# V kept in two scratch copies, each in the order of one dilation, and loaded with one transfer per dilation and head pair

## What was changed

The scratch becomes two: `vscr4` holds a sequence's V in the order of dilation 4, `vscr1` in the order of dilation 1, so that both are read as rows of 128 partitions. Each tile of V is stored twice, once into each. `V4s` and `V1s` are each loaded with one transfer instead of 16; `V16` is loaded with 4 transfers from `vscr4` instead of one. The first load of a batch waits for what uses the SBUF it writes and for the stores of V, and no longer for the last transposes and copies of q and k; the load of `bdw` and the loads of pair 1, behind it, wait for the last write of the normalised q.

```diff
-    vscr = nc.dram_tensor("vscr", [2, S, 768], BF16).ap()
+    vscr4 = nc.dram_tensor("vscr4", [2, S, 768], BF16).ap()
+    vscr1 = nc.dram_tensor("vscr1", [2, S, 768], BF16).ap()
...
+        def v_places_free(q, b):
+            n = (b + 1) * NT
+            q.wait_ge(T.a_sq, n)
+            q.wait_ge(T.v_t1, n)
+            q.wait_ge(T.g_hb, n)
+            q.wait_ge(T.p_hT, n)
+            q.wait_ge(T.p_in, 5 * n)
+            for s in range(2):
+                q.wait_ge(T.d_vout[s], 256 * (b + 1))
...
             def store_v(g):
...
-                e.dma_start(out=vscr[g // NT % 2, SLOT[i] * 128:(SLOT[i] + 1) * 128, :],
-                            in_=v_sb[g % 2][:].rearrange("p a e -> p (a e)")).then_inc(T.d_vout[g % 2], 16)
+                v = v_sb[g % 2][:].rearrange("p a e -> p (a e)")
+                for scr, j in ((vscr4, 4), (vscr1, 16)):
+                    o = scr[g // NT % 2].rearrange("(j s u) e -> s j u e", j=j, s=NT)
+                    e.dma_start(out=o[SLOT[i]], in_=v).then_inc(T.d_vout[g % 2], 16)
...
             def load_V16(b, hp):
                 q.wait_ge(T.p_pv, 2 * ((b * 8 + 2 * hp - 1) * 10 + 2))
-                e.dma_start(out=V16[:], in_=vscr[b % 2, :, hp * 192:(hp + 1) * 192].rearrange("(s u) e -> u s e", u=128)
-                            ).then_inc(T.d_V16, 16)
+                src = vscr4[b % 2, :, hp * 192:(hp + 1) * 192].rearrange("(j s u) e -> j u s e", j=4, s=NT)
+                for j in range(4):
+                    e.dma_start(out=V16[32 * j:32 * (j + 1), :, :], in_=src[j]).then_inc(T.d_V16, 16)
...
             def load_V(b, hp):
...
-                for a in range(4):
-                    for w in range(4):
-                        e.dma_start(out=V4s[sl][w * 32:(w + 1) * 32, a, :, :], in_=v4[a, w]).then_inc(T.d_V4[sl], 16)
...
-                for j in range(16):
-                    e.dma_start(out=V1s[sl][:, j, :], in_=v1[j]).then_inc(T.d_V1[sl], 16)
+                e.dma_start(out=V4s[sl][:].rearrange("p j a e -> p (j a) e"),
+                            in_=vscr4[b % 2, :, hp * 192:(hp + 1) * 192].rearrange("(x p) e -> p x e", p=128)
+                            ).then_inc(T.d_V4[sl], 16)
+                e.dma_start(out=V1s[sl][:],
+                            in_=vscr1[b % 2, :, hp * 192:(hp + 1) * 192].rearrange("(j p) e -> p j e", p=128)
+                            ).then_inc(T.d_V1[sl], 16)
...
-                a1_over(q, b)
-                for s in range(2):
-                    q.wait_ge(T.d_vout[s], 128 * (b + 1))
+                v_places_free(q, b)
                 load_V(b, 0)
+                q.wait_ge(T.g_qb, (b + 1) * NT)
                 e.dma_start(out=bdw[:], in_=b_dw[0:1, :].partition_broadcast(128)).then_inc(T.d_bdw, 16)
                 for hp in range(1, 4):
                     load_V(b, hp)
                     load_V16(b, hp)
```

More of the change, by code:

```diff
@@ L363, in pv @@
                         if hp > 0:
-                            q.wait_ge(T.d_V16, 16 * (b * 3 + hp))
+                            q.wait_ge(T.d_V16, 64 * (b * 3 + hp))
                     else:
-                        q.wait_ge((T.d_V1, T.d_V4)[p][sl], 256 * (2 * b + hp // 2 + 1))
+                        q.wait_ge((T.d_V1, T.d_V4)[p][sl], 16 * (2 * b + hp // 2 + 1))
                     P = PT[(2 * G + hh) % 4]
@@ L376, in pv @@
                             o = pp[:, 2 * hh + a - 2 * hf, :].rearrange("p (w u) -> p w u", u=128)[:, :, lo:hi]
-                            l = V4s[sl][:, a, j, 64 * hh:64 * hh + 128]
+                            l = V4s[sl][:, j, a, 64 * hh:64 * hh + 128]
                             i = mm(o, l, P[:, col:col + 4 * n].rearrange("p (w u) -> p w u", w=4), False, False)
@@ L557, in s3 @@
                 q.wait_ge(T.p_in, 5 * g + 3)
-                q.wait_ge(T.d_vout[g % 2], 16 * (g // 2))
+                q.wait_ge(T.d_vout[g % 2], 32 * (g // 2))
                 e.activation(out=v_sb[g % 2][:].rearrange("p a (t e) -> p a t e", e=64)[:, :, 0:3:2, :],
@@ L1171, in load_V @@
                     q.wait_ge(T.p_pv, 20 * (b * 8 + 2 * (hp - 1)))
-                src = vscr[b % 2, :, hp * 192:(hp + 1) * 192]
-                v4 = src.rearrange("(a w j u) e -> a w u j e", a=4, w=4, u=32)
-                for a in range(4):
-                    for w in range(4):
-                        e.dma_start(out=V4s[sl][w * 32:(w + 1) * 32, a, :, :], in_=v4[a, w]).then_inc(T.d_V4[sl], 16)
-                v1 = src.rearrange("(s j u) e -> j s u e", s=16, u=8)
-                for j in range(16):
-                    e.dma_start(out=V1s[sl][:, j, :], in_=v1[j]).then_inc(T.d_V1[sl], 16)
+                e.dma_start(out=V4s[sl][:].rearrange("p j a e -> p (j a) e"),
[4 more added lines that the diff above has]
+                            ).then_inc(T.d_V1[sl], 16)
             def load_x2(g):
```

## The program it belongs to

```python
DILATED_PATTERNS = ((128, 1), (512, 4), (2048, 16))     # window, dilation

def _dilated_attention(q, k, v, g_q, g_k):              # 8 heads of 64, SEQ = 2048
    ...
    for (w, d) in DILATED_PATTERNS:
        # query t attends to keys t + d*j, |j| <= 64, with an ALiBi bias;
        # gives o and the log of the softmax denominator, lse
        results.append(_dilated_band_attention(q, k, v, slopes, w, d))
    lses = jnp.stack([r[1] for r in results], axis=0)
    wts = jax.nn.softmax(lses, axis=0)
    o = sum(wts[i][..., None] * results[i][0] for i in range(len(results)))
```

## Where the time went without the edit

| what | us |
|---|---|
| time, median of 3 runs (lowest to highest) | 3823.91 (3817.75 to 3843.85) |
| the profiled execution's own time | 3811.93 |
| its span (slowest of 8 cores, core 0) | 3810.9 |
| spans of the 8 cores | 3775.7 to 3810.9 |
| PE matmul busy | 3358.5 (88%) |
| ACT busy | 1440.9 (38%) |
| DVE busy | 1180.1 (31%) |
| POOL busy | 1128.9 (30%) |
| mean rate of the DMA | 80 GB/s |

### One profiled run, no edit

One profiled execution on the slowest core, in us unless ns is written; L12 is line 12 of the kernel. 1 busy time (PEld: TensorE's weight loads), 2 busy tenths in 40 slices (PEclk: granted clock), 3 DMA queues, 4 the chain that ended last, 5 costly groups with the idle time before them and its releaser, 6 DMA issues.

```text
span 3810.9 us, 72794 instructions; the slowest of 8 cores (3775.7 to 3810.9 us)
## 1 busy us (share of the span) xinstructions
PE 3358.5 (88%) x27360; PEld 2226.9 (58%) x27360; DVE 1180.1 (31%) x1940; ACT 1440.9 (38%) x2642; POOL 1128.9 (30%) x837
## 2 busy tenths in 40 slices
PE   3978778887797879888599999999999999899998
PEld 1435533464344634455377776777767777677776
DVE  1433544325442364326222222222222222222221
ACT  1327733385345834386122232222222222222221
POOL 3645256404571057404112211112111112121111
PEclk9988999899898989999799999999999999999999
DMA  9634274334533253134901101010111101011010
GB/s 179 121 68 101 81 204 113 79 71 161 155 93 71 86 196 99 51 76 141 295 24 45 36 32 59 26 45 29 40 40 45 45 23 45 34 51 45 23 45 23
DMA packets 203207, 304.88 MB, mean 80 GB/s; under 512 B 106960, under 2 KB 144848, under 8 KB 201520
## 3 DMA queue, kind: packets, MB, share of 16 engines
q1 hardware_dynamic: 180112, 261.44, 22.5%
q0 software_dynamic: 22752, 38.80, 6.7%
HBM read 257.35 MB, written 99.45 MB: 94 GB/s over the span
## 4 chain that ended last, share of the span: by engine, by line
PE 58%; DMA 9%; issue 8%; POOL 7%; DVE 7%; SPq 5%; ACT 4%; DVEq 0%; POOLq 0%; ACTq 0%
PE pp L266 56%; DMA s_xt<-x 7%; POOL s_small L991 3%; POOL s_hbB L1106 2%; SPq L1181 2%; SPq L1177 1%; DVE s_t1B L915 1%; ACT L704 1%; ACT s_PT L572 1%; DMA s_wa<-w_ada 1%; DVE s_t L752 1%; DMA s_V<-vscr 1%; PE pp L484 1%; DMA s_modm<-mod_s 1%; DVE pp L848 1%
## 5 line engine op out<-in xcount | busy, mean ns | idle before, releaser
L266 PE MATMUL pp<-s_wd,s_actT 128*128 128x512 bf16 x2816 | 725.8, 380 | 53.2 <-DVE s_actT L933 53.0
L704 ACT ACTIVATE s_sgB<-pp 128x256 f32<-128x256 f32 x704 | 270.4, 384 | 1304.0 <-PE pp L266 1194.4
L266 PE MATMUL pp<-s_h2T,s_wg 128*128 128x256 bf16 x5632 | 734.8, 274 | 3.3 <-DMA s_wd<-wdb 3.3
L266 PE MATMUL pp<-s_h2T,s_wu 128*128 128x256 bf16 x5632 | 733.0, 273 | 0.0
L933 DVE TENSOR_TENSOR s_actT<-pp,s_sgB 128x256 bf16<-128x256 f32 x704 | 295.7, 424 | 1396.3 <-ACT s_sgB L704 1363.2
L266 PEld LDWEIGHTS pp<-s_h2T,s_wg 128*128 128x128 bf16 x5632 | 550.7, 98 | 205.5 <-issue 5.8
L266 PE MATMUL pp<-s_w_in_sb,s_hT 128*128 128x512 bf16 x2560 | 595.1, 391 | 77.3 <-DVE s_qkb L783 52.2
L266 PEld LDWEIGHTS pp<-s_h2T,s_wu 128*128 128x128 bf16 x5632 | 552.7, 98 | 65.5
L266 PEld LDWEIGHTS pp<-s_w_in_sb,s_hT 128*128 128x128 bf16 x2560 | 250.6, 100 | 394.7 <-issue 132.6
L266 PEld LDWEIGHTS pp<-s_wd,s_actT 128*128 128x128 bf16 x2816 | 273.6, 98 | 245.3 <-issue 64.6
L1106 POOL TENSOR_TENSOR s_hbB<-s_t1B,s_modm 128x1024 bf16<-128x1024 f32 x64 | 150.3, 2349 | 871.6 <-DVE s_t1B L915 871.6
(11 more groups left out here) (106 smaller groups left out, 3227.1 us busy)
## 6 DMA issues: line engine op xcount, KB each, us to landing
s_xt<-x SPq DMA_DIRECT2D x128, 512.0 KB, 5.6
x1s<-s_xt SPq DMA_DIRECT2D x64, 512.0 KB, 3.8
s_x1b<-x1s SPq DMA_DIRECT2D x32, 1024.0 KB, 6.2
out<-s_ot SPq DMA_DIRECT2D x64, 512.0 KB, 2.9
s_V<-vscr SPq DMA_DIRECT2D x512, 48.0 KB, 2.2
s_wa<-w_ada POOLq DMA_DIRECT2D x12, 1024.0 KB, 30.9
vscr<-s_v_sb SPq DMA_DIRECT2D x64, 192.0 KB, 1.9
s_V<-vscr SPq DMA_DIRECT2D x12, 768.0 KB, 5.8
```

The lines of the kernel that those rows point to most:

```text
L266: return e.matmul(o, lhsT=l, rhs=r, start=st, stop=sp, skip_group_check=True)
L704: e.activation(out=sgB[J % 2][:], in_=pp[:, 4 + J % 3, 0:256], func=AF.Silu).then_inc(T.a_gu, 1)
```

## On the chip

New time over old: 1.005, so close to no change.

The changed kernel took 3844.21 us (median of 21 runs), the kernel before 3820.11 us (median of 21 runs beside it). The ratio is 1.005, with a 95% interval of 1.0032 to 1.0068: slower by half a per cent, where 3780 us had been forecast.

A forecast was written before the change was run, and what follows sets the result against it. At each batch's attention start, TensorE was taken to wait for V, fed by SyncE's queue. Removing three waits gives 8 + 3 = 11 us per batch, 44 in all, carried through to 3780 us, range 3762 to 3802.

The forecast's parts named there:

- all three waits for V per batch: Attention: TensorE's 12 waits for V over the kernel, together 40.5 us, all expected gone; 11 us per batch, 44 in all.
- the first half of ten steps: Start of each batch's attention: TensorE runs out of V twice, 4.52 and 2.65 us; at most 9.7 us back, 8 counted.
- the wait for V16 of the next pair: Third wait per batch in attention, put down to V16 of pair 1 issued behind that pair's 32; about 3 us back.
- The loads came later than forecast: Start of attention: first load near 278 us, V4 there near 284, V1 near 290, wanted near 289.5 and 295.
- The second store of each tile: Stores of V on SyncE: claimed off TensorE's path, costing one more short issue per tile period of some 10 us.
- The way to end not faster: Doubled stores delay SyncE's x loads or V's staging-buffer reuse: 0.7 us more for each of 64 tiles, ending at 3825 us.
- the first of the two ways: Doubled stores hold up SyncE's loads of x; the other way was holding up reuse of V's two staging buffers.

## Review

### Why the prediction was wrong

**The cause.** The load of x stood behind the stores of V in SyncE's order, and the projection waits for x. With two stores of V ahead of it, x was there 9.04 us after the copy of V that it follows, instead of 6.43, and the four projections took 59.0 us longer, more than the 43.0 us that attention gave back. With that one order swapped, x ahead of the same two stores, x was there after 5.99 us, the projections took 863.5 us, much as the 867.1 of the kernel before, and the kernel 3772.14 us, a ratio of 0.987 to the kernel before.

**What was right: the attention.** The forecast was that all three waits for V per batch go and that a batch gives back 11 us, 44 in all. The waits went, and the attention of the four batches fell from 559.6 to 516.6 us. With the stores left as they were and only the loads changed, the kernel took 3771.05 us, a ratio of 0.9881; 1.2% of 3820 is 45 us. That the sum came out so close is partly luck. It put 8 us per batch on the first half of ten steps, which could give back at most 9.7, and 3 us on the wait for V16 of the next pair. Read from the traces of all cores like the stages, from the first product with V of one half to that of the next, the first halves gave back 40.1 us over the four batches, 10.0 each, and the second halves, at whose end the third wait stood, 4.7 us, 1.2 each; what comes behind them took some 3 us more than before. In batch 0 of the slowest cores the first half fell from 25.70 to 13.92 us, so 9.7 us was no bound. The loads came later than forecast, 2.8 us after the last projection matmul (in batch 0) instead of 1, and took 7.8 us to land instead of 5.8, but were still in time.

**The step that failed.** "The second store of each tile is off TensorE's path, at one more short issue per tile period of some 10 us." The issue was priced by the room in SyncE's period, and what stands behind it was not looked at. SyncE had room (in one tile on core 4 both stores took 1.11 us to issue); the load of x behind the stores had none. And only the second store was priced: the new form of the first, in four runs of 32 rows instead of one block, was put at nothing, though with that store alone and no second one the projections took 913.4 us, 46.3 us more than before. In the kernel before, ScalarE's group of squares of x idled 219.5 us, nearly all for the load of x, and in a steady tile it had already waited 0.24 us for it. So there was no slack for what is put ahead of that load: the wait grew to 372.9 us, and with it TensorE's idling before the projection's matmuls from 77.3 to 134.4 us. The page of before had said so: on the chain of work that ended last, the loads of x (those of the output projection among them) come second, with 7% of the span, ahead of SyncE's issues of the loads of V (2% and 1%) and the loads themselves (1%), which the change went after; in the kernel after, x has 9%. The line of before, then of after:

```profile
PE pp L266 56%; DMA s_xt<-x 7%; POOL s_small L991 3%; POOL s_hbB L1106 2%; SPq L1181 2%; SPq L1177 1%; DVE s_t1B L915 1%; ACT L704 1%; ACT s_PT L572 1%; DMA s_wa<-w_ada 1%; DVE s_t L752 1%; DMA s_V<-vscr 1%; PE pp L484 1%; DMA s_modm<-mod_s 1%; DVE pp L848 1%
...
PE pp L279 58%; DMA s_xt<-x 9%; POOL s_hbB L1119 2%; POOL s_small L1004 2%; ACT s_PT L585 1%; DVE s_t1B L928 1%; ACT L717 1%; DMA s_wa<-w_ada 1%; DVE s_o_sb L824 1%; ACT s_sqq L565 1%; DVE pp L861 1%; ACT s_lz L606 1%; PE pp L497 1%; SPq L1302 1%; DMA s_modm<-mod_s 1%
```

**The other side was named, but the forecast did not go by it.** The way to end not faster was that the doubled stores hold up SyncE's loads of x, at 0.7 us per tile and 3825 us in the end. It came so by the first of the two ways, at 59.0 / 64 = 0.92 us per tile, and the median was 3844.21 us, a ratio of 1.005. So the outcome lay within 1%, which had 0.36, and not among those faster by over 1%, which had 0.61.

**Number and form of the stores.** Both count, and they do not add. Against one contiguous store per tile (projections 858.8 us), two contiguous stores cost 45.2 us, one store in four runs of 32 rows 54.6, and the change's two stores 67.3. The change's second store goes out in sixteen runs of 8 rows; no run had that form alone. The part of a second store is visible as issue time (0.79 us instead of 0.33 in the tiles compared) and as 128 more packets ahead of x. The form is visible in the packet records of one tile on core 4: of a contiguous store 16 packets are in flight at once, and the last starts about 1.5 us after the issue; of the store in runs of 32 rows mostly 4 are, from about 1.2 to 5.2 us after the issue. The packets of x behind it come in two lots: at most 12 to 13 in flight until 3.75 us, and the last at most 4 at a time, until 6.5 us. The Trainium skill, "DMA: Bandwidth & Descriptors", section "Why a DMA increments its semaphore by 16 and not by 1", says that a transfer runs on the largest number of engines, up to 16, that divides the slowest dimension (other than of size 1) of both its access patterns. By that rule the store, with 128 partitions on one side and [4, 32] rows on the other, would run on 4 engines, and the 4 packets in flight agree. The Trainium skill, the same page, section "Queues, rings and completion order", says that each engine takes its descriptors in ring order. The x packets that come last, 4 at a time, agree.

**What stays open.** The order swap moves x ahead in SyncE's issues and in the DMA queues at once, so no run parts the two. The traces give a split: as means over tiles 4 to 15 of all batches and cores, x was issued 1.65 us after V's copy with the change instead of 0.70, so 0.95 of the 2.61 us of delay had passed before its issue and 1.66 came behind it; with one store in runs of 32 rows it was 0.22 before and 1.90 behind. Not tried was why the first microsecond of delay costs most: against one contiguous store with the loads of the change, 1.23 us of it cost 45.2 us of projection, 2.78 us cost 67.3.

### What to carry to other kernels

A transfer that nothing waits for soon still has a price if it stands ahead of one that somebody waits for, in the same issuing engine's order. Before adding such a transfer, look up what is issued right behind it and whether its consumer already idles for it; if it does, issue that load first. And look at a store's form, not only at its bytes: the store in four runs of 32 rows, with 4 packets in flight instead of 16, cost the projections 54.6 us against the contiguous one, by what stood behind it.

### What the runs showed of the hardware that was not expected

- A store's issue time on SyncE differed with its form: 0.33 us for 128 contiguous rows, 0.52 us for the same rows in four runs of 32.
- The same 192 KB with the same 128 packets of 1536 bytes were through about 1.5 us after the issue when contiguous, and about 5.2 us after it in four runs of 32 rows (one tile of core 4 each).
- One issue for 768 KB in pieces of 384 bytes is not always short: the first of the two loads of a pair took 0.40 us on SyncE, the second, right behind it, 3.00 us at the start of attention.
